# Joining the two maps of a differential attention ahead of the transposes, and projecting the first token tile within the attention's last steps

## Chip, cores, metric

One core of a Trainium2 chip. The metric is the device time of one execution in microseconds (us); less is better. The kernel before takes 1071.84 us, the median of 3 runs (1071.44 to 1075.18).

## What is computed

Two transformer layers on 256 tokens of width 1024, with four SwiGLU feed-forward stages (hidden width 2816), all matrices in float32. The first layer has a sparse attention with gates; the second one has the differential attention that the change is about:

```python
def diff_mixer(x, k1, k2, v, w_q, lq1, lk1, lq2, lk2, subln_g, w_out, positions, lambda_init):
    q = (x @ w_q).reshape(B, S, 2, H, Dh) * (Dh ** -0.5)          # H = 8 heads, Dh = 64
    q1, q2 = partial_rope(q[:, :, 0], positions), partial_rope(q[:, :, 1], positions)
    lam = exp(sum(lq1 * lk1)) - exp(sum(lq2 * lk2)) + lambda_init
    ...
    a = softmax(q1 @ k1) - lam * softmax(q2 @ k2)                 # causal
    o = a @ v                                                     # v has 128 columns per head
    o = rms_norm(o, subln_g) * (1.0 - lambda_init)
    return o.reshape(B, S, D_MODEL) @ w_out
```

Then comes a layer norm of `alpha * x + f`, and the last feed-forward stage.

## The kernel before, in words

Tokens lie in two tiles of 128. Each matrix product is made of three passes (`three`, L1191 to L1195): weights and activations are split into a high part (rounded) and a low part (the rest), and hi*hi, hi*lo and lo*hi are summed in PSUM. Weights come in units of 128 x 2048, four slots in a ring: the sync queue loads a unit into `raw` once the low split of the unit four back is done (`lo_ready`), ScalarE writes the high part (L575), VectorE the low part (L781); GpSimd does both for a few units (L502, L503), in quarters. The order on each engine is written out by hand; engines wait on semaphores only, so whatever is queued behind a wait stands still.

The stage of the change: after the query projection `diff_q` (units n0 to n0+3) keys and queries are turned by TensorE into `trb` (two banks in turn), copied by ScalarE or VectorE into `dks` and `dqs`. The queries of the second token tile pass VectorE (L1102), GpSimd's rope (L488 to L491), ScalarE (L603) and VectorE (L808), and are turned late, within the loop (`LATE_PARTS`).

Then 12 jobs run in a loop of steps (`job_steps`), software-pipelined: step i has the scores of job i, the transposes of job i-2, the values of job i-3. Jobs 0 to 3 are of token tile 0, two heads each; 4 to 11 of tile 1, one head each. Four heads make a turn: turns end with jobs 1, 3, 7, 11. The score banks are `acc` 0, `acc` 1 and `aux` 0, in rotation. For each job TensorE makes both maps (L1375 to L1377), VectorE the maxima (L930), ScalarE the exponentials with their sums (L664) into `probs`, TensorE turns four blocks (L1252), ScalarE copies them (L589), and TensorE multiplies by v into `acc` 2 for the first map and `acc` 3 for the second (L1396). At the end of a turn VectorE scales both results by the inverse sums and lambda (L1134 to L1138), subtracts, squares, sums (L1151 to L1154), GpSimd takes the inverse root (L557), VectorE scales again (L1161, L1162). TensorE turns the two halves of tile 0's result in steps 10 and 11 (`TILE0_DONE`).

Behind the loop `out_stage` projects: tile 0 (48 matmuls into `acc` 0 and 1) with tile 1's transposes ahead of its last unit, then tile 1 with the transposes of tile 0's normed rows ahead of its last unit. The four units of the projection (`diff_out`, n0+4 to n0+7) are split by GpSimd (three) and by ScalarE and VectorE (the last, behind the loop). VectorE norms tile 0 (L822 to L835), splits two units of the last feed-forward stage, tile 0's activations, another unit, norms tile 1, splits the fourth unit. The norm's weights are loaded by GpSimd (L475) into `norm_gb`, whose space `probs` shares, so behind the last transposes of the loop.

Of the kernel before, what the change touches and what calls it, by code (L numbers as in the profile page):

```python
# [89 lines left out]
TILE0_DONE = {"nsa": (14, 15), "diff": (10, 11)}  # L90
# [115 lines left out]
def build_program(nc, x_in, const, squares_in, w_gates, w_ups, w_downs, ln_g, ln_b, w_in, w_out_a,  # L206
                  cmp_pos, cmp_w1, cmp_b1, cmp_w2, w_kv, w_q, lambdas, subln_g, w_out_b, out):
    with ExitStack() as ctx:
# [38 lines left out]
        rms = sb("rms", [P, 2, 4, 4])  # L247
# [56 lines left out]
        score_bank = [acc[:, 0], acc[:, 1], aux[:, 0]]  # L304

# [46 lines left out]
        pool_step = sem("pool_step")  # L352
        rms_ready = sem("rms_ready")
        rms_pow = sem("rms_pow")
# [96 lines left out]
        def _(pool):  # L451
# [40 lines left out]

            def split_units(n0, n1):

                for n in range(n0, n1):
                    slot, (k, c) = n % SLOTS, unit_shape(n)
                    pool.wait_ge(raw_in[slot], 16 * (n // SLOTS + 1))
                    pool.wait_ge(unit_used, n - SLOTS + 1)
                    for q in range(4):
                        part = slice(q * k * c // 4, (q + 1) * k * c // 4)  # L500
                        hi = w_hi[:, slot, part]
                        link(pool.tensor_copy(hi, raw[:, slot, part]))  # L502
                        ins = pool.tensor_tensor(w_lo[:, slot, part], raw[:, slot, part], hi.bitcast(F32),  # L503
                                                 ALU.subtract)
                    ins.then_inc(lo_ready, 1)
                    pool.wait_ge(lo_ready, n + 1)
                    pool.sem_inc(hi_ready, 1)
# [46 lines left out]
            split_units(UNIT_OF["diff_out"], UNIT_OF["diff_out"] + 2)  # L554
            for k in range(len(DIFF_TURNS)):
                pool.wait_ge(rms_ready, k + 1)
                pool.tensor_tensor(rms[:, 1, k, :], rms[:, 0, k, :], half_pow[:], ALU.pow).then_inc(rms_pow, 1)  # L557
                if k == 1:
                    split_units(UNIT_OF["diff_out"] + 2, UNIT_OF["diff_out"] + 3)
                if k == len(DIFF_TURNS) - 2:  # L560
                    load_norm(4)
# [6 lines left out]
        def _(act):  # L568
# [85 lines left out]
            def exps(kind, jobs, i, base):  # L654

                _, tok, heads, _ = jobs[i]
                width = P * (tok + 1)
                act.wait_ge(max_ready, base + i + 1)
# [3 lines left out]
                for h in heads:  # L662
                    for m in range(2):
                        ins = act.activation(probs[:, i % 3, k * width:(k + 1) * width],  # L664
                                             score_bank[i % 3][:, k * width:(k + 1) * width], ACT.Exp,
                                             bias=neg_max[:, i % 3, k:k + 1],
                                             accum_out=sums[:, tok, m, h:h + 1])
                        k += 1
                ins.then_inc(exp_done, 1)

            def copy_p(kind, j):
                copy_turned(("p", kind, j), turned_probs[:, j % 2].rearrange("p (k c) -> p k c", c=P))

# [62 lines left out]
            act.activation(lam[:, 0:2], lam[:, 0:2], ACT.Exp).then_inc(lam_exp, 1)  # L736

# [3 lines left out]
            for part in (0, 2):  # L741
                copy_heads(("kr", "diff"), 1, part, dks[:, 0])
            for tok in range(TOKS):
# [5 lines left out]
            for i, sc, tr, pv in job_steps(DIFF_JOBS):  # L749
                if tr:  # L750
                    copy_p("diff", i - 2)
                for part in LATE_PARTS["diff"].get(i, ()):
                    copy_heads(("qr", "diff"), 1, part, dqs)
                if sc:
                    exps("diff", DIFF_JOBS, i, len(NSA_JOBS))
                if i in TILE0_DONE["diff"]:
                    x_high("diff_o", 0, [TILE0_DONE["diff"].index(i)])
            act.wait_ge(lo_ready, n0 + 7)
            split_units(n0 + 7, n0 + 8)
# [9 lines left out]
        def _(dve):  # L769
# [155 lines left out]
            def maxima(jobs, i, base):  # L925
# [4 lines left out]
                dve.tensor_reduce(neg_max[:, i % 3, 0:maps],  # L930
# [736 lines left out]
```

## Time and profile before

| | us |
|---|---|
| median of 3 runs | 1071.84 |
| the profiled execution | 1070.39 |
| its span, first to last instruction | 1068.3 |
| TensorE busy, share of the span | 1033.2 (97%) |
| VectorE busy | 596.3 (56%) |
| ScalarE busy | 460.7 (43%) |
| GpSimd busy | 125.1 (12%) |

The mean granted clock of TensorE is 0.997 of full speed. The busy shares are means over stages with different limits; the stage of the change lies between 803 and 882 us of the span. Busy time of TensorE is modelled, since matmuls overlap.

### The profile page before, as it was taken

How to read it: one execution, taken by the hardware profiler on the slowest of the kernel's cores; microseconds unless marked ns; L12 is line 12 of the kernel's file. 1: busy time of each engine (PE TensorE's matmuls, PEld its weight loads, DVE VectorE, ACT ScalarE, POOL GpSimd, SP SyncE). 2: the span in 40 equal slices, each digit the busy share in tenths (PEclk: the TensorE clock that was granted, in tenths of full speed). 3: DMA queues.
4: the chain of work that ended last, by engine and by line, in shares of the span. 5: the costliest groups of instructions: out<-in, count | busy, mean ns of one | idle time of the engine just before them, and what ended most of it. 6: DMA issues, size and time to landing. Idle time of an engine off the chain costs nothing.

```text
span 1068.3 us, 13273 instructions
## 1 busy us (share of the span) xinstructions
PE 1033.2 (97%) x5334; PEld 868.8 (81%) x5334; DVE 596.3 (56%) x543; ACT 460.7 (43%) x568; POOL 125.1 (12%) x157
## 2 busy tenths in 40 slices
PE   7999999999999999999999999999997899999997
PEld 6888888889898788898878888888876778888885
DVE  4455543854755754462575544554666884455444
ACT  4555432333773454452434334433436444454430
POOL 1000000232911100000012000000017510000001
PEclk9999999999999999999999999999999999999999
DMA  9656545470311665454447654463522246446531
GB/s 348 220 175 213 206 169 188 138 257 2 110 50 45 234 216 204 166 179 176 158 160 261 218 188 157 158 236 126 209 99 69 90 159 235 157 160 212 179 118 40
DMA packets 78652, 178.51 MB, mean 167 GB/s; under 512 B 2992, under 2 KB 12352, under 8 KB 78608
## 3 DMA queue, kind: packets, MB, share of 16 engines
q1 hardware_dynamic: 76128, 169.16, 45.5%
q0 software_dynamic: 2480, 8.72, 2.5%
q8 instruction: 33, 0.54, 0.2%
q14 instruction: 11, 0.09, 0.0%
HBM read 176.82 MB, written 1.05 MB: 167 GB/s over the span
## 4 chain that ended last, share of the span: by engine, by line
PE 82%; DVE 13%; POOL 3%; ACT 1%; DMA 1%; issue 1%; SPq 0%; POOLq 0%; DVEq 0%; ACTq 0%
PE acc L1193 24%; PE acc L1195 24%; PE acc L1194 24%; DVE w_lo L781 4%; PE trb L1252 4%; PE acc L1396 2%; POOL rstd L480 1%; DVE stats L827 1%; DVE x L835 1%; DVE y L822 1%; PE acc L1375 1%; DMA raw<-ffn_w_gate 1%; DVE neg_max L930 1%; DVE xt_lo L791 1%; PE aux L1445 1%
## 5 line engine op out<-in xcount | busy, mean ns | idle before, releaser
L781 DVE TENSOR_TENSOR w_lo<-raw,w_hi 128x2048 fp32r<-128x2048 f32 (+1 forms) x153 | 348.7, 2283 | 217.4 <-ACT w_hi L575 217.4
L575 ACT ACTIVATE w_hi<-raw 128x2048 fp32r<-128x2048 f32 (+1 forms) x153 | 291.7, 1908 | 259.0 <-PE acc L1195 252.1
L1193 PE MATMUL acc<-w_hi,xt_hi 128*128 128x512 f32 (+1 forms) x992 | 378.8, 382 | 6.0 <-DVE w_lo L781 4.6
L1195 PE MATMUL acc<-w_hi,xt_lo 128*128 128x512 f32 (+1 forms) x992 | 371.9, 375 | 0.0
L1194 PE MATMUL acc<-w_lo,xt_hi 128*128 128x512 f32 (+1 forms) x992 | 371.4, 374 | 0.0
L1193 PEld LDWEIGHTS acc<-w_hi,xt_hi 128*128 128x128 f32 x992 | 186.9, 188 | 41.0 <-DVE w_lo L781 6.5
L1195 PEld LDWEIGHTS acc<-w_hi,xt_lo 128*128 128x128 f32 x992 | 186.7, 188 | 34.2
L1194 PEld LDWEIGHTS acc<-w_lo,xt_hi 128*128 128x128 f32 x992 | 187.1, 189 | 31.4
L1193 PE MATMUL acc<-w_hi,ht_hi 128*128 128x512 f32 x352 | 139.4, 396 | 0.0
L1195 PE MATMUL acc<-w_hi,ht_lo 128*128 128x512 f32 x352 | 138.9, 395 | 0.0
L1194 PE MATMUL acc<-w_lo,ht_hi 128*128 128x512 f32 x352 | 138.9, 395 | 0.0
L480 POOL TENSOR_SCALAR rstd<-mean_var 128x1 f32<-128x1 f32 x12 | 15.2, 1268 | 796.0 <-DVE mean_var L829 787.9
L1195 PEld LDWEIGHTS acc<-w_hi,ht_lo 128*128 128x128 f32 x352 | 66.3, 188 | 15.5
L1193 PEld LDWEIGHTS acc<-w_hi,ht_hi 128*128 128x128 f32 x352 | 66.3, 188 | 15.0
L1194 PEld LDWEIGHTS acc<-w_lo,ht_hi 128*128 128x128 f32 x352 | 66.3, 188 | 15.0
L619 ACT ACTIVATE ht_hi<-trb 128x512 f32 (+2 forms) x48 | 26.7, 556 | 109.1 <-PE trb L1252 109.1
L851 DVE TENSOR_TENSOR ht_lo<-trb,ht_hi 128x512 f32 (+2 forms) x48 | 30.5, 642 | 72.7 <-ACT ht_hi L619 72.7
L615 ACT ACTIVATE y<-acc 128x512 f32<-128x512 f32 (+1 forms) x48 | 27.0, 563 | 73.3 <-PE acc L1195 73.3
L846 DVE SCALAR_TENSOR_TENSOR y<-y,acc 128x512 f32<-128x512 f32 (+1 forms) x48 | 30.7, 639 | 45.4 <-ACT y L615 45.4
L583 ACT ACTIVATE xt_hi<-trb 128x512 fp32r<-128x512 f32 x32 | 17.7, 596 | 64.4 <-PE trb L1252 64.4
L503 POOL TENSOR_TENSOR w_lo<-raw,w_hi 128x512 fp32r<-128x512 f32 x28 | 37.8, 1349 | 2.2
L1252 PE MATMUL trb<-id_r,y 128*128 128x128 f32 x200 | 30.5, 272 | 3.8 <-POOL y L525 1.7
(176 smaller groups left out, 735.0 us busy)
## 6 DMA issues: line engine op xcount, KB each, us to landing
raw<-ffn_w_gate SPq DMA_DIRECT2D x44, 1024.0 KB, 5.2
raw<-ffn_w_up SPq DMA_DIRECT2D x44, 1024.0 KB, 5.3
raw<-ffn_w_down SPq DMA_DIRECT2D x44, 1024.0 KB, 5.0
raw<-w_kv SPq DMA_DIRECT2D x8, 1024.0 KB, 5.8
raw<-w_in SPq DMA_DIRECT2D x6, 1024.0 KB, 5.7
raw<-w_out_a SPq DMA_DIRECT2D x4, 1024.0 KB, 7.1
raw<-w_q SPq DMA_DIRECT2D x4, 1024.0 KB, 5.3
raw<-w_out_b SPq DMA_DIRECT2D x4, 1024.0 KB, 4.9
```

The costliest lines, as they stand in the source:

```text
L480: link(pool.tensor_scalar(rstd[:, tok, 0:1], mean_var[:, tok, 1:2], EPS, None, ALU.add))
L503: ins = pool.tensor_tensor(w_lo[:, slot, part], raw[:, slot, part], hi.bitcast(F32), ALU.subtract)
L575: act.activation(w_hi[:, slot, 0:k * c], raw[:, slot, 0:k * c], ACT.Copy).then_inc(hi_ready, 1)
L615: act.activation(sil[:, tok, 0:c], acc[:, 2 * tok, 0:c], ACT.Silu).then_inc(silu_done, 1)
L619: act.activation(ht_hi[:, bass.ds(4 * g, k), tok * P:(tok + 1) * P], trb[:, bank, 0:k * P].rearrange("p (k c) -> p k c", c=P), ACT.Copy).t ...
L781: dve.tensor_tensor(w_lo[:, slot, 0:k * c], raw[:, slot, 0:k * c], w_hi[:, slot, 0:k * c].bitcast(F32), ALU.subtract).then_inc(lo_ready, 1)
L846: dve.scalar_tensor_tensor(h_nat[:, tok, 0:c], sil[:, tok, 0:c], 0.5, acc[:, 2 * tok + 1, 0:c], ALU.mult, ALU.mult).then_inc(acc_free, 1)
L851: dve.tensor_tensor(ht_lo[:, bass.ds(4 * g, k), tok * P:(tok + 1) * P], trb[:, bank, 0:k * P].rearrange("p (k c) -> p k c", c=P), ht_hi[:, ...
L1193: pe.matmul(out_ap, s_hi, hi, start=first, stop=False)
L1194: pe.matmul(out_ap, s_hi, lo, start=False, stop=False)
L1195: return pe.matmul(out_ap, s_lo, hi, start=False, stop=last)
L1252: ins = pe.transpose(trb[:, bank, j * P:(j + 1) * P], b, ident)
```

## The change

VectorE joins the two maps of a job right after the exponentials: `first += second * share`, where `share` is -lambda times the first sum over the second sum. Only the joined map is turned, copied and multiplied by v, so a job has two blocks in place of four, and its result is the difference up to a factor (the first sum), which the root mean square norm takes up: EPS is multiplied by the squared sum. The second map's exponentials are written back to their score bank. The scores of a job now wait for the join of the job three back (two back from job 10 on, where the banks are `aux` 0 and 1 only). ScalarE squares and sums a turn's result from PSUM, VectorE combines (`diff_sums`), GpSimd takes the root, VectorE scales from PSUM (`diff_norm`, four operations of 128 columns). `acc` 2 and 3 hold turns in alternation.

The projection of tile 0 is cut into eight pieces of six matmuls (`diff_out_piece`): pieces 0 to 4 stand in steps 10 to 13, 5 and 6 behind the loop, then tile 1's transposes, then piece 7. Units 0 and 1 of the projection are split by ScalarE and VectorE in pieces between the key copies, units 2 and 3 by GpSimd, unit 3 in two halves between the roots; the load of the norm's weights comes behind the last root. On VectorE the last key copy comes ahead of `diff_queries_out(1)` (L1102), and the low split of the second tile's queries (L808) behind the maxima of job 0.

The core of the diff (the functions that fall away stand above):

```diff
-TILE0_DONE = {"nsa": (14, 15), "diff": (10, 11)}
+TILE0_DONE = {"nsa": (14, 15), "diff": (7, 9)}
+DIFF_NORM_STEP = {0: 6, 1: 8, 2: 12}
+DIFF_OUT_STEPS = {10: (0,), 11: (1,), 12: (2, 3), 13: (4,)}
...
+        diff_bank = [score_bank[i % 3] for i in range(9)] + [aux[:, 1], aux[:, 0], aux[:, 1]]
...
-            split_units(UNIT_OF["diff_out"], UNIT_OF["diff_out"] + 2)
-            for k in range(len(DIFF_TURNS)):
+            n = UNIT_OF["diff_out"] + 2
+            def diff_root(k):
                 pool.wait_ge(rms_ready, k + 1)
...
+                pool.tensor_tensor(rms[:, 2, k, :], rms[:, 1, k, :], half_pow[:], ALU.pow).then_inc(rms_pow, 1)
+            pool.wait_ge(beside_ready, 8)
+            pool.wait_ge(lo_ready, n)
+            split_unit(n)
+            diff_root(0)
+            split_unit(n + 1, range(2))
+            diff_root(1)
+            split_unit(n + 1, range(2, 4))
+            diff_root(2)
+            diff_root(3)
+            load_norm(4)
...
+                bank = diff_bank[i] if kind == "diff" else score_bank[i % 3]
...
-                        ins = act.activation(probs[:, i % 3, k * width:(k + 1) * width],
-                                             score_bank[i % 3][:, k * width:(k + 1) * width], ACT.Exp,
+                        s = bank[:, k * width:(k + 1) * width]
+                        p = s if kind == "diff" and m else probs[:, i % 3, k * width:(k + 1) * width]
+                        ins = act.activation(p, s, ACT.Exp,
...
+            def copy_joined(j):
+                t = TURN_OF["p", "diff", j]
+                act.wait_ge(tr_full, t + 1)
+                act.activation(turned_probs[:, j % 2, 0:2 * P], trb[:, t % 2, 0:2 * P], ACT.Copy).then_inc(
+                    tr_free[t % 2], 1)
+            def squares_of(turn):
+                act.wait_ge(turn_full, len(NSA_TURNS) + turn + 1)
+                for k in range(4):
+                    ins = act.activation(branch[0][:, k * DIFF_V:(k + 1) * DIFF_V],
+                                         acc[:, 2 + turn % 2, k * DIFF_V:(k + 1) * DIFF_V], ACT.Square,
+                                         accum_out=rms[:, 0, turn, k:k + 1])
+                ins.then_inc(squares_summed, 1)
...
+            split_units(n0 + 4, n0 + 5)
             for part in (0, 2):
                 copy_heads(("kr", "diff"), 0, part, dks[:, 0])
             split_beside(6)
             for part in (0, 2):
                 copy_heads(("kr", "diff"), 1, part, dks[:, 0])
+                split_parts(n0 + 5, (part, part + 1))
...
                 if sc:
                     exps("diff", DIFF_JOBS, i, len(NSA_JOBS))
+                if tr:
+                    copy_joined(i - 2)
+                if i > 3:
+                    for part in LATE_PARTS["diff"].get(i, ()):
+                        copy_heads(("qr", "diff"), 1, part, dqs)
+                if pv >= 0 and DIFF_JOBS[pv][3]:
+                    squares_of(DIFF_JOBS[pv][0])
                 if i in TILE0_DONE["diff"]:
                     x_high("diff_o", 0, [TILE0_DONE["diff"].index(i)])
-            act.wait_ge(lo_ready, n0 + 7)
-            split_units(n0 + 7, n0 + 8)
...
+            split_parts(n0 + 4, (0, 1))
+            copy_heads("kr", 0, 1, dks[:, 0])
+            split_parts(n0 + 4, (2, 3))
+            copy_heads("kr", 0, 3, dks[:, 0])
             split_beside(6)
...
+            copy_heads("kr", 1, 1, dks[:, 0])
+            copy_heads("kr", 1, 3, dks[:, 0])
+            split_parts(n0 + 5, (0,))
+            copy_heads("ks", 0, 1, dks[:, 1])
+            split_parts(n0 + 5, (1,))
+            copy_heads("ks", 0, 3, dks[:, 1])
             copy_heads("ks", 1, 1, dks[:, 1])
+            copy_heads("ks", 1, 3, dks[:, 1])
             diff_queries_out(1)
-            copy_heads("ks", 1, 3, dks[:, 1])
             for part in (1, 3):
                 copy_heads("qr", 0, part, dqs)
-            split_beside(7)
-            def diff_read(turn):
+            split_parts(n0 + 5, (2, 3))
...
+            def join_maps(i):
+                _, tok, heads, _ = DIFF_JOBS[i]
+                width = P * (tok + 1)
+                hs = slice(heads[0], heads[-1] + 1)
+                dve.wait_ge(exp_done, len(NSA_JOBS) + i + 1)
+                link(dve.reciprocal(share[:, 1, hs], sums[:, tok, 1, hs]))
+                link(dve.scalar_tensor_tensor(share[:, 0, hs], sums[:, tok, 0, hs], lam[:, 3:4], share[:, 1, hs],
+                                              ALU.mult, ALU.mult))
+                for k, h in enumerate(heads):
+                    first = probs[:, i % 3, 2 * k * width:(2 * k + 1) * width]
+                    second = diff_bank[i][:, (2 * k + 1) * width:(2 * k + 2) * width]
+                    ins = dve.scalar_tensor_tensor(first, second, share[:, 0, h:h + 1], first, ALU.mult, ALU.add)
+                ins.then_inc(maps_joined, 1)
+            def diff_sums(turn):
                 tok, g = DIFF_TURNS[turn]
...
+                first_sums = sums[:, tok, 0, 4 * g:4 * g + 4]
+                link(dve.scalar_tensor_tensor(rms[:, 1, turn, :], first_sums, EPS, first_sums, ALU.mult, ALU.mult))
+                dve.wait_ge(squares_summed, turn + 1)
+                dve.scalar_tensor_tensor(rms[:, 1, turn, :], rms[:, 0, turn, :], 1.0 / DIFF_V, rms[:, 1, turn, :],
+                                         ALU.mult, ALU.add).then_inc(rms_ready, 1)
+            def diff_norm(turn):
                 tok, g = DIFF_TURNS[turn]
...
+                o, to = acc[:, 2 + turn % 2], dq[:, tok, g * 512:(g + 1) * 512]
                 dve.wait_ge(rms_pow, turn + 1)
...
+                for k in range(4):
+                    at = slice(k * DIFF_V, (k + 1) * DIFF_V)
+                    ins = dve.scalar_tensor_tensor(to[:, at], o[:, at], rms[:, 2, turn, k:k + 1], sub_g[:], ALU.mult,
+                                                   ALU.mult)
+                ins.then_inc(turn_mixed, 1)
...
+                    maxima(DIFF_JOBS, i, len(NSA_JOBS), diff_bank[i])
+                if i == 0:
+                    split_beside(7)
+                if i and i - 1 < len(DIFF_JOBS):
+                    join_maps(i - 1)
+                if i <= 3:
+                    for part in LATE_PARTS["diff"].get(i, ()):
+                        copy_heads("qr", 1, part, dqs)
+                for turn in range(len(DIFF_TURNS) - 1):
+                    if i == DIFF_NORM_STEP[turn]:
                         diff_norm(turn)
                 if pv >= 0 and DIFF_JOBS[pv][3]:
-                    diff_read(DIFF_JOBS[pv][0])
+                    diff_sums(DIFF_JOBS[pv][0])
                 if i in TILE0_DONE["diff"]:
                     x_low("diff_o", 0, [TILE0_DONE["diff"].index(i)])
...
+            diff_norm(len(DIFF_TURNS) - 1)
...
+            def diff_values(j):
+                turn_no, tok, heads, last = DIFF_JOBS[j]
+                if j == 0:
+                    pe.wait_ge(acc_free, e + 1)
+                elif DIFF_JOBS[j - 1][3] and turn_no >= 2:
+                    pe.wait_ge(turn_mixed, len(NSA_TURNS) + turn_no - 1)
+                copied("p", "diff", j)
+                k = 0
+                for h in heads:
+                    for kb in range(tok + 1):
+                        ins = pe.matmul(acc[:, 2 + turn_no % 2, (h % 4) * DIFF_V:(h % 4 + 1) * DIFF_V],
+                                        turned_probs[:, j % 2, k * P:(k + 1) * P],
+                                        v_b[:, kb, h * DIFF_V:(h + 1) * DIFF_V], start=(kb == 0), stop=(kb == tok))
+                        k += 1
+                if last:
+                    ins.then_inc(turn_full, 1)
+            def diff_out_piece(kt):
+                n = UNIT_OF["diff_out"] + kt // 2
+                if kt == 0:
+                    pe.wait_ge(exp_done, len(NSA_JOBS) + 8)
+                    pe.wait_ge(maps_joined, 8)
+                if kt % 4 == 0:
+                    copied("x", "diff_o", 0, kt // 4)
+                pe.wait_ge(lo_ready, n + 1)
+                for c in range(2):
+                    cols = slice(c * 512, (c + 1) * 512)
+                    ins = three(acc[:, c], xt_hi[:, kt, 0:P], xt_lo[:, kt, 0:P], weights(w_hi, n)[:, kt % 2, cols],
+                                weights(w_lo, n)[:, kt % 2, cols], kt == 0, kt == KT - 1)
+                if kt == KT - 1:
+                    finish(0, ins)
...
                     for tok, part in parts:
                         copied("ks", "diff", tok, part)
                 if sc:
-                    scores(DIFF_JOBS, i, base, lambda h, m: dqs[:, 8 * m + h],
+                    if i >= 3:
+                        pe.wait_ge(maps_joined, i - 1 - (i < 10))
+                    scores(DIFF_JOBS, i, diff_bank[i], lambda h, m: dqs[:, 8 * m + h],
                            lambda h, m, part: dks[:, part, 8 * m + h])
+                for kt in DIFF_OUT_STEPS.get(i, ()):
+                    diff_out_piece(kt)
                 if tr:
-                    turn_p("diff", i - 2, base)
+                    pe.wait_ge(maps_joined, i - 1)
+                    _, tok, heads, _ = DIFF_JOBS[i - 2]
+                    turn(("p", "diff", i - 2), [probs[:, (i - 2) % 3, j * P:(j + 1) * P]
+                                                for j in ((0, 1) if tok else (0, 2))])
                 for part in LATE_PARTS["diff"].get(i, ()):
                     turn_heads(("qr", "diff"), 1, part, 7)
                 if pv >= 0:
-                    values("diff", DIFF_JOBS, pv,
-                           lambda h, m, kb: v_b[:, kb, h * DIFF_V:(h + 1) * DIFF_V], DIFF_V, diff_first, 4)
+                    diff_values(pv)
                 if i in TILE0_DONE["diff"]:
                     half = TILE0_DONE["diff"].index(i)
                     pe.wait_ge(turn_mixed, len(NSA_TURNS) + half + 1)
                     turn_wide(("x", "diff_o", 0), dq[:, 0, :], [half])
-            out_stage("diff_out", "diff_o")
+            for kt in (5, 6):
+                diff_out_piece(kt)
+            pe.wait_ge(turn_mixed, len(NSA_TURNS) + len(DIFF_TURNS))
+            turn_wide(("x", "diff_o", 1), dq[:, 1, :])
+            diff_out_piece(7)
+            group(1, FILL_OF["diff_out", 0, 1], UNIT_OF["diff_out"], range(4), rows_unit(xt_hi, xt_lo, KT),
+                  {3: lambda: turn_x("diff_out", 0)}, ("x", "diff_o", 1))
             ffn_stage("ffn3", lambda: turn_x("diff_out", 1), ("x", "diff_out"), False)
```

## Rows read from the trace of the kernel before

**Rows 1.** Windows: busy time of each engine, granted clock (PEclk), over the loop.
```profile
core 0: us, PE busy (x) PEld busy (x) DVE busy (x) ACT busy (x) POOL busy (x), PEclk, DMA share, GB/s
807.40:843.30 35.90, 27.87 (x246) 26.10 (x245) 29.52 (x46) 23.35 (x82) 27.50 (x27) 1.00 0.21 64
```
**Rows 2.** Chain that ended last: start us, us on the chain, engine, tile, line.
```profile
803.38 1.23 DVE k_nat L1102
...
810.91 2.90 ACT norm_gb L664 x16
...
859.17 1.23 DVE y L822
...
881.63 0.50 PE acc L1193
```
**Rows 3.** Timeline of TensorE: start us, us, line, operation, idle time before it.
```profile
805.35 1.06 PE L1252 MATMUL trb<-id_r,y 128*128 128x128 f32 x8 [1.57 <-DVE dks L814]
...
817.26 0.47 PE L1375 MATMUL acc<-dks,dqs 128*128 128x256 f32 x2 [0.79 <-ACT dqs L589]
...
817.62 0.48 PE L1375 MATMUL acc<-dks,dqs 128*128 128x256 f32 x2
...
818.89 1.06 PE L1396 MATMUL acc<-v_b,y 128*128 128x128 f32 x8
...
843.29 0.63 PE L1252 MATMUL trb<-id_r,norm_gb 128*128 128x128 f32 x4 [2.15 <-DVE xt_lo L791]
...
858.75 0.39 PE L1195 MATMUL acc<-w_hi,xt_lo 128*128 128x512 f32 x1
858.97 0.39 PE L1193 MATMUL acc<-w_hi,xt_hi 128*128 128x512 f32 x1
```
**Rows 4.** Timeline of VectorE, in the loop.
```profile
808.40 1.88 DVE L808 TENSOR_TENSOR xt_lo<-k_nat,xt_lo 128x1024 fp32r<-128x1024 f32 x1 [0.19 <-ACT xt_lo L603]
810.20 1.27 DVE L930 TENSOR_REDUCE neg_max<-acc 128x4 f32<-128x512 f32 x2
...
819.04 0.98 DVE L1135 TENSOR_SCALAR share<-share,lam 128x4 f32<-128x4 f32 x1
...
826.36 0.23 DVE L1135 TENSOR_SCALAR share<-share,lam 128x4 f32<-128x4 f32 x1
```
**Rows 5.** ScalarE: timeline, and one row of the groups by form (mean ns).
```profile
784.61 1.28 ACT L736 ACT_TABLE_LOAD   x1
...
826.25 0.47 ACT L664 ACTIVATE norm_gb<-acc,neg_max 128x256 f32<-128x256 f32 x1 [1.94 <-DVE neg_max L930]
...
827.17 0.59 ACT L589 ACTIVATE y<-trb 128x512 f32<-128x512 f32 x1
...
L619 ACT ACTIVATE ht_hi<-trb 128x256 fp32r<-128x256 f32 x8 | 3.0, 375 | 14.4 <-PE trb L1252 14.4
```
**Rows 6.** VectorE's groups by form: busy us, mean ns of one, idle before.
```profile
L1015 DVE TENSOR_TENSOR cs<-aux,cst 128x256 f32<-128x256 f32 x2 | 0.8, 416 | 1.3 <-PE aux L1475 1.3
...
L781 DVE TENSOR_TENSOR w_lo<-raw,w_hi 128x2048 fp32r<-128x2048 f32 x14 | 31.8, 2286 | 13.6 <-ACT w_hi L575 13.6
...
L1094 DVE TENSOR_TENSOR y<-lam_in 128x128 f32<-128x128 f32 x1 | 0.3, 281 | 0.0
```
**Rows 7.** Timeline of GpSimd: a quarter's subtraction, and an inverse root.
```profile
818.73 1.27 POOL L503 TENSOR_TENSOR w_lo<-raw,w_hi 128x512 fp32r<-128x512 f32 x1
...
842.63 1.01 POOL L557 TENSOR_TENSOR rms<-rms,half_pow 128x4 f32<-128x4 f32 x1 [1.55 <-DVE rms L1154]
```
**Rows 8.** Line L475, the loads of the norm's weights: issue to landing.
```profile
DMA to landing us min/median/max: 4.1/5.0/9.9
```
**Rows 9.** Windows of 2 us, columns as in rows 1.
```profile
826.00:828.00 2.00, 0.03 (x1) 0.03 (x1) 1.93 (x6) 1.51 (x5) 0.73 (x1) 1.00 1.01 379
...
842.00:844.00 2.00, 0.71 (x7) 0.74 (x8) 1.45 (x5) 0.04 (x1) 1.01 (x1) 1.00 0.86 229
844.00:846.00 2.00, 2.00 (x12) 2.00 (x11) 0.00 (x0) 2.00 (x2) 1.19 (x2) 0.52 0.81 311
```

## What I expect of the change, and why

> **What bounds the kernel now.** I read the busy times stage by stage first, then the chain of work that ended last, then the timelines of the engines. The windows show where time can be had at all: in the loop over the twelve differential jobs TensorE is busy 27.87 of 35.90 us and VectorE 29.52, ScalarE and GpSimd less [rows 1]. No engine is full there; a handful of in-order engines wait for each other. The change doesn't touch the feed-forward stages, which make up most of the kernel. So everything is won or lost between 803 and 882 us.
>
> The chain tells which instant counts. It runs through VectorE's L1102 at 803.38, through the loop, through tile 0's projection, and from 859.17 (L822, the norm of tile 0) on it is VectorE again, up to 881.63, where TensorE resumes after waiting for weight splits [rows 2]. Behind 859.17 nothing changes but its start, so **the gain is how much earlier the norm of tile 0 starts**. Its condition is that tile 0's 48 projection matmuls are done; they run just ahead of tile 1's first at 858.97 [rows 3].
>
> **The change, part by part.**
>
> *Ahead of the loop.* The last key copy on VectorE moves from behind L1102 to ahead of it. In before it makes TensorE idle 1.57 us ahead of the query transposes at 805.35 [rows 3]. Of two more weight units split on ScalarE and VectorE (units 0 and 1 of the projection) all but half a unit falls into waits for transposes, which I cost at nothing; without that cover it would be 0.57 us a quarter (2.286 for a unit) [rows 6]. The sync queue's order of loads stays; the first loads of the last feed-forward stage, which wait for these splits, only come sooner. The half unit on VectorE comes after the query copies (L1102 ends at 804.6, the copy behind it frees the bank for the last query transposes, and their copy ends near 806.6) and beside GpSimd's rope; I allow 1.6 us for its two quarters. The first maxima then start at 808.2, against 810.20 [rows 4], since the split of L808 now comes behind them. They give 0.69 us; the first exponentials start near 808.95, also later than ScalarE's own half of that split, which ends by 808.40 [rows 4]. Gain so far: 2 us against 810.91 [rows 2].
>
> *Prices in the loop.* A maxima is 0.63 (two in 1.27) [rows 4]. Exponentials: sixteen instructions for eight 128-wide ones take 2.90, so a job of tile 0 takes 1.45; a job of tile 1 takes 0.92 (826.25 to 827.17) [rows 2, 5]. That half of them is written to PSUM isn't shown; I take the same price. The narrower copy of turned weights is 0.375 and occupies about 0.35 [rows 5]. Scores of a tile-1 job take two times 0.36 (817.26 to 817.62) and end some 0.2 later; two transposes are half of 0.63, two value matmuls a quarter of 1.06 [rows 3]. A join is a reciprocal and a scalar step of some 0.2 each, as the uncontended 0.23 of L1135 [rows 4], and then one 256-wide operation (0.416) or two 128-wide ones (0.28, the second overlapping) [rows 6]: about 0.9. Four 128-wide norm operations come to 0.9.
>
> *GpSimd's share.* While GpSimd splits a unit, small VectorE operations wait for it: the same L1135 takes 0.98 beside a GpSimd subtraction begun at 818.73, and 0.23 alone [rows 4, 7]. Each of the joins has one such scalar step. GpSimd now starts its unit at 810.2, after the split of L808, for some 8 us, and has two half units later. I charge 0.5 us to joins 0, 1, 2 and 7 (joins 5 and 6 have slack); bounds 0 and 1.3 us each, the length of one GpSimd operation.
>
> *The new wait.* For each turn ScalarE squares 4 heads, and VectorE waits inside the sums, with the next maxima queued behind; and ScalarE has nothing to do until those maxima. Square isn't in the trace. Exp is 0.36 with its accumulator read (2.90 by eight); a plain copy, twice as wide and without that read, takes 0.375 [rows 2, 5]. My estimate is 0.30, between 0.25 and 0.36: 1.2 us a turn. In the steps below VectorE waits 0.5 to 2 us for them, three times; this is what keeps the loop from running at VectorE's own pace.
>
> *Laid end to end.* Step 1: maxima to 810.75, join 0 to 812.1. Step 2: maxima to 812.8, exponentials to 814.2, join 1 to 814.1, query copy to 814.75. Step 3: maxima to 815.35, join 2 to 816.7, the second late query copy to 817.3. Scores 4 need that copy: 817.35, where before has 817.26 [rows 3]. **The 2 us won at the start are gone by step 4.** Step 4: maxima to 819.0, exponentials to 820.0, then on ScalarE a copy, a late query copy and the squares to 822.1; sums to 822.35. Step 5: maxima to 822.95, join 4 to 823.8. Step 6: exponentials 824.8 to 825.75, copy, squares to 827.3, sums to 827.55. Step 7: maxima to 828.15, exponentials to 829.15, copy and first x split to 830.7. Step 8: maxima to 831.3, join 7 to 832.7, norm to 833.5. Step 9: maxima to 834.1, second x split to 836.7. Step 10: maxima to 837.3, exponentials to 838.3, copy, squares to 839.9, sums to 840.15. Step 11: maxima to 840.8, exponentials to 841.8.
>
> *The projection in the loop.* A piece is six matmuls, each 0.23 behind the other (858.75 to 858.97) [rows 3]: 1.37 us. Piece 0 (step 10) and piece 1 (step 11) fit while VectorE and ScalarE finish: TensorE is through step 11 at 840.7. From there TensorE is the bound: pieces 2 and 3 to 843.45, transposes and values to 843.85, piece 4 to 845.2, the last transposes, copy and values to 846.45 (half of the value matmuls and transposes are gone, which is why five pieces fit). Then squares to 847.65, sums to 847.9, GpSimd's root 1.01 [rows 7] with its hand-overs to 849.0, norm to 849.95. Pieces 5 and 6 cover this up to 849.0; TensorE waits 1 us, turns tile 1 by 850.9, and piece 7 ends at 852.4. The norm of tile 0 starts at 852.45. **Gain: 859.17 - 852.45 = 6.7 us.**
>
> *Behind it.* The norm weights are loaded by GpSimd only after the last root, now behind it in its queue: issued from 849.0, landed after 4.1 to 5.0 us [rows 8], so by 854.6 with the second issue; needed 2.8 us after the norm starts, at 855.3. It just fits. A later landing would delay VectorE's chain one for one.
>
> **Sum.** The profiled execution took 1070.39 us (span 1068.3), 1.45 below the median of the runs, 1071.84. 1070.39 - 6.7 = 1063.7 for the profiled one, **1065.1 us** against the median.
>
> **The rivals.**
>
> [...]
>
> *GpSimd blocks nothing.* If the scalar steps of the joins slip between its operations, 2 us come back, and shorter squares add 0.5: 1062.6. For it: L1135 took 0.23 in one instance. Against: it took 0.98 in another.
>
> *Square needs its own table.* Then each turn costs ScalarE a load for Square and, but for the last, one back for Exp: seven of 1.28 us [rows 5], 9.0 us, all in the stretch in which VectorE waits for squares or for the next exponentials: 1065.1 + 9.0 = 1074.1, slower than before. It decides from six loads on (7.7 us, over the 6.7 won). For it: a change from another function to Exp did bring the load at 784.61. Against: ScalarE's copies alternate with Exp in the loop, and no load stands there. [...]
>
> *Norm weights late, or GpSimd blocking at its upper bound.* 3 us are lost: 1068.1.
>
> **How the numbers follow.** The forecast holds with 0.45, the clock rival with 0.22, GpSimd blocking nothing with 0.15, the late weights or full blocking with 0.13, the table with 0.05. A measurement of this kernel can tell about 0.5% (5.4 us) from no change, so 1066.5 is the border: the forecast lies below it in about four cases of five, given 1.5 us of doubt in its fifteen steps, the clock rival in two of five. Faster: 0.36 + 0.09 + 0.15 = 0.60; slower by over 0.5%: 0.05, mostly the table with its loads also delaying TensorE; same: 0.35. The range goes from 1061.0 (no blocking, the shortest squares, a step or two shorter) to 1070.0 (low clock and full blocking together); the table lies outside.
>
> **What would show it.** The first maxima near 808.2; scores 4 no earlier than in before; VectorE idle ahead of the last scalar operation of the sums, with ScalarE's squares as releaser, three times; pieces back to back from step 11 on; about 1 us of wait ahead of tile 1's transposes; the norm of tile 0 near 852.5, and the rest of the kernel shifted as a whole. Table loads between Exp and Square, a granted clock near 0.5 in the pieces, or VectorE waiting for the norm weights would make it wrong.

## The result and the profile after

The changed kernel takes 1069.35 us, the median of 8 runs (1065.43 to 1071.28), against 1073.98 for 8 runs of the kernel before: a ratio of 0.996 (95% interval 0.9941 to 0.9979). The forecast was 1065.1, a ratio of 0.9937 to the 1071.84 of the first three runs. So 6.7 us were forecast and 4.6 came, and, as will be seen, for the larger part not from where the forecast looked.

First where the time went. The profiled execution took 1069.49 us, span 1067.6. The starts of VectorE's norm of a tile (`y<-x,acc`) mark the ends of stages. Here are two of them in the kernel before, and the anchor of the stage of the change, the last row pass (`x<-y,rstd`) of tile 1 ahead of it; the norm of tile 0 at 859.17 stands in [rows 2]:

```profile
189.34 1.22 DVE L822 SCALAR_TENSOR_TENSOR y<-x,acc 128x1024 f32<-128x1024 f32 x1 [6.85 <-PE acc L1195]
...
336.49 1.22 DVE L822 SCALAR_TENSOR_TENSOR y<-x,acc 128x1024 f32<-128x1024 f32 x1 [1.28 <-PE acc L1195]
...
779.49 1.28 DVE L835 SCALAR_TENSOR_TENSOR x<-y,rstd,norm_gb 128x1024 f32<-128x1024 f32 x1 [0.84 <-POOL rstd L481]
```

VectorE's timeline after, the same lines with four of the loop between them:

```profile
188.40 1.22 DVE L872 SCALAR_TENSOR_TENSOR y<-x,acc 128x1024 f32<-128x1024 f32 x1 [6.68 <-PE acc L1257]
...
339.60 1.22 DVE L872 SCALAR_TENSOR_TENSOR y<-x,acc 128x1024 f32<-128x1024 f32 x1 [1.28 <-PE acc L1257]
...
781.13 1.28 DVE L885 SCALAR_TENSOR_TENSOR x<-y,rstd,norm_gb 128x1024 f32<-128x1024 f32 x1 [0.84 <-POOL rstd L488]
...
810.54 0.68 DVE L980 TENSOR_REDUCE neg_max<-acc 128x4 f32<-128x512 f32 x1
...
824.79 0.16 DVE L1214 SCALAR_TENSOR_TENSOR rms<-rms 128x4 f32<-128x4 f32 x1 [1.92 <-ACT y L705]
...
833.94 1.08 DVE L1200 SCALAR_TENSOR_TENSOR share<-sums,lam,share 128x1 f32<-128x1 f32 x1
...
844.91 0.16 DVE L1214 SCALAR_TENSOR_TENSOR rms<-rms 128x4 f32<-128x4 f32 x1 [3.60 <-ACT y L705]
...
859.14 1.22 DVE L872 SCALAR_TENSOR_TENSOR y<-x,acc 128x1024 f32<-128x1024 f32 x1
```

Read as differences, after against before (a negative number is a gain):

| stretch | change, us |
|---|---|
| to the first norm, 189.34 (first feed-forward stage) | -0.94 |
| on to 336.49 (first attention) | +4.05 |
| on to the anchor, 779.49 (two feed-forward stages; 443.00 to 441.53) | -1.47 |
| on to the norm of tile 0, 859.17 [rows 2] (the stage of the change; 79.68 to 78.01) | -1.67 |
| on to the end of the span (the last feed-forward stage; 209.13 to 208.46) | -0.67 |

The stage of the change gains 1.67 us, not 6.7. Three stretches with no changed instruction gain 3.1 together (0.16 of it ahead of the first feed-forward stage), and a fourth loses 4.05. Times of the stage are given below as microseconds behind the anchor, since the shifts ahead of it would hide it: the norm of tile 0 was forecast at 72.96 (852.45 - 779.49) and came at 78.01, 5.05 late.

Within the stage TensorE's timeline after and the windows show where:

```profile
814.04 0.69 PE L1314 MATMUL trb<-id_r,norm_gb 128*128 128x128 f32 x2 [1.91 <-DVE norm_gb L1205]
...
820.19 0.48 PE L1432 MATMUL acc<-dks,dqs 128*128 128x256 f32 x2 [0.34 <-DVE dqs L864]
...
835.60 0.44 PE L1314 MATMUL trb<-id_r,norm_gb 128*128 128x128 f32 x2 [1.90 <-DVE norm_gb L1205]
...
839.43 0.78 PE L1255 MATMUL acc<-w_hi,xt_hi 128*128 128x512 f32 x1
...
844.35 0.47 PE L1255 MATMUL acc<-w_hi,xt_hi 128*128 128x512 f32 x1
```

Windows of 2 us after, columns as in [rows 1]:

```profile
812.00:814.00 2.00, 0.14 (x2) 0.00 (x0) 1.93 (x7) 1.71 (x10) 1.43 (x2) 0.83 0.89 298
814.00:816.00 2.00, 1.96 (x10) 1.96 (x11) 1.92 (x6) 1.94 (x12) 1.92 (x3) 0.50 0.54 207
816.00:818.00 2.00, 2.00 (x13) 2.00 (x13) 0.56 (x2) 0.40 (x3) 1.92 (x3) 0.50 0.00 0
...
834.00:836.00 2.00, 0.40 (x4) 0.40 (x5) 1.97 (x5) 1.17 (x5) 1.01 (x1) 1.00 0.00 0
836.00:838.00 2.00, 1.14 (x9) 0.71 (x7) 1.93 (x7) 0.79 (x3) 0.00 (x0) 0.81 0.85 222
838.00:840.00 2.00, 1.93 (x7) 1.65 (x8) 0.99 (x3) 0.99 (x4) 0.00 (x0) 0.50 0.79 306
840.00:842.00 2.00, 2.00 (x6) 1.54 (x5) 1.24 (x5) 1.02 (x4) 0.00 (x0) 0.50 0.00 0
```

Twice TensorE idles 1.9 us for a join (L1205), and then the granted clock is 0.50 for some 7 us: from 813 to 820 and from 837 to 844. Such a drop is called a fall below. The second fall takes the scores of job 10 and piece 0 with it: that piece lasts 2.7 us (839.43 to 842.13). In the profiled execution before, the clock fell once in this stage, to 0.52 from 844 to 846, at the end of the loop [rows 9]. Besides, VectorE waits for the squares (L705), up to 3.60 us with the next maxima behind. Three causes are thus to be told apart: that the falls of the clock took the gain (theory 1 in the first seven experiments), that the waits between VectorE and ScalarE hold the loop, whatever the clock does (theory 2), and what shortens stages which nobody touched (theories A and B in the last four).

### The profile page after: what moved, and what is told of

It is laid out like the page before. It is cut to its first block, busy times and chain, and to the rows that moved or that the text cites. A ratio compares the mean times of both kernels' runs of the same rounds, so it can differ in the third digit from the quotient of the medians.

```text
span 1067.6 us, 13192 instructions
## 1 busy us (share of the span) xinstructions
PE 1031.0 (97%) x5262; PEld 866.7 (81%) x5262; DVE 594.5 (56%) x577; ACT 463.6 (43%) x602; POOL 115.1 (11%) x149
## 4 chain that ended last, share of the span: by engine, by line
PE 81%; DVE 12%; POOL 2%; issue 1%; ACT 1%; DMA 1%; SPq 0%; POOLq 0%; DVEq 0%; ACTq 0%
PE acc L1255 24%; PE acc L1257 24%; PE acc L1256 24%; PE trb L1314 4%; DVE w_lo L831 4%; PE acc L1453 2%; DMA raw<-ffn_w_up 1%; POOL rstd L487 1%; PE acc L1432 1%; DVE stats L877 1%; DVE x L885 1%; DVE y L872 1%; DVE neg_max L980 1%; ACT w_hi L594 1%; PE aux L1502 1%
## 5 line engine op out<-in xcount | busy, mean ns | idle before, releaser
L509 POOL TENSOR_TENSOR w_lo<-raw,w_hi 128x512 fp32r<-128x512 f32 x24 | 32.1, 1337 | 1.9
```

## Experiments

Each is set against the kernel before; "norm" is the norm of tile 0 behind the anchor (before 79.68, after 78.01, forecast 72.96), "below 0.9" the 2 us windows of the loop in which the granted clock is below 0.9.

**1. Fill the idle time.** Small matmuls of the identity go into the half of `aux` that is free up to job 9:

```diff
+                for _ in range({2: 24, 5: 10, 6: 10, 7: 10, 8: 10, 9: 24}.get(i, 0)):
+                    pe.matmul(aux[:, 1, 0:P], id_bf[:], id_bf[:], start=True, stop=True)
                 if sc:
```

> The changed kernel with 88 matmuls added that nobody reads (128x128 bf16, into aux 1 while it is free): 24 ahead of the scores of job 2, 10 ahead of those of jobs 5 to 8, 24 ahead of job 9. They stand ahead of scores that are early, so that TensorE works through the stretches in which it stood idle when its clock fell. [...]

**2. Take the wait for squares off VectorE.** The sums of turns 0 to 2 come one step later, when ScalarE has long squared:

```diff
-                if pv >= 0 and DIFF_JOBS[pv][3]:
-                    diff_sums(DIFF_JOBS[pv][0])
+                if pv >= 1 and DIFF_JOBS[pv - 1][3]:
+                    diff_sums(DIFF_JOBS[pv - 1][0])
...
+            diff_sums(len(DIFF_TURNS) - 1)
             diff_norm(len(DIFF_TURNS) - 1)
```

> The changed kernel with VectorE's sums of a turn one step later, behind the next maxima and join, so that these no longer stand behind the wait for ScalarE's squares. Theory 1 (clock): the waits for squares shrink from 1.9 and 3.6 us to under 0.5, but both falls of the clock stay; 0 to 2 us are won, ratio 0.994 to 0.996. Theory 2 (waits): 3 us or more are won, ratio 0.993 or less.

**3. Both edits.**

> Both edits: the idle stretches of TensorE filled, and the sums one step later. Theory 1: as the filled kernel alone or up to 2 us below it, 0.990 to 0.992. Theory 2: as the late sums alone.

**4. The join alone, the pieces behind the loop.**

```diff
-DIFF_OUT_STEPS = {10: (0,), 11: (1,), 12: (2, 3), 13: (4,)}
+DIFF_OUT_STEPS = {}
...
-            for kt in (5, 6):
+            for kt in range(7):
```

> The changed kernel with pieces 0 to 4 of tile 0's projection moved behind the loop: the joined maps alone. By my sum the five pieces in the loop are worth 6.85 us less what the loop's end gives back, some 4 us, at full clock. Theory 1: since pieces 0 and 1 run at half speed in the loop and TensorE is emptier without any, the norm of tile 0 starts 1 to 3 us later than in the changed kernel, ratio 0.997 to 0.999. Theory 2: 4 us or more later, ratio 1.000.

| | median us | ratio (95%) | norm | below 0.9 |
|---|---|---|---|---|
| 1 fill | 1064.59 | 0.9922 (0.9903 to 0.9941) | 75.85 | 820 to 824 |
| 2 sums late | 1063.37 | 0.9912 (0.9894 to 0.9931) | 74.95 | 810 to 818, 834 to 838 |
| 3 both | 1066.36 | 0.9933 (0.9913 to 0.9954) | 74.85 | 818 to 822 |
| 4 join alone | 1067.64 | 0.9959 (0.9944 to 0.9975) | 78.80 | 810 to 818, 834 to 846 |

For run 1 theory 1 had the norm 4 to 5 us sooner than in the change, theory 2 under 1.5: it met neither. Run 2 met the number of theory 2. Both suspects cost: filling gains 2.16 us of the stage, late sums 3.06. They don't add up (74.85). Part of the reason is in the trace of the first run: it has a fall of its own (0.50 from 820 to 822) at step 4, where TensorE waits 1.82 us for the late query copy.

```profile
818.76 0.48 PE L1432 MATMUL acc<-dks,dqs 128*128 128x256 f32 x2 [1.82 <-DVE dqs L864]
```

The fourth run says what the pieces are worth within the loop as the change has it, with both falls: 0.79 us (78.80 to 78.01), less than either theory's number (1 to 3, or 4 and more). Of its pieces only piece 0 runs slow in the loop, 2.7 us; piece 1 starts at 844.35, with the clock back at 1.00, and takes 1.47. The third run's stage is that of the second, as theory 2 expected. Its ratio is worse though the stage is no longer; the stretches ahead of the stage vary by more than that (last section).

**5 and 6. Fill that place as well**, with the sums where the change has them, and late:

```diff
+                if i == 4:
+                    for _ in range(24):
+                        pe.matmul(aux[:, 1, 0:P], id_bf[:], id_bf[:], start=True, stop=True)
                 if i in (4, 8):
```

> The changed kernel with 112 small matmuls of the identity into the unused half of aux: the 88 of the first filled run and 24 more ahead of the wait for the late query copies at step 4, where that run's TensorE still idled 1.82 us and its clock fell to 0.50. The sums stay where the change put them. Theory 1 (the falls of the clock took the gain): no stretch of the loop below 0.9, tile 0's normalization at 74.5 to 75.0 us behind VectorE's last row pass of tile 1 (75.85 with one fall left, 78.01 with two), ratio 0.989 to 0.992. Theory 2 (the waits between VectorE and ScalarE hold the loop): clock up as well, but the normalization stays at 75.6 to 76.0, ratio 0.992 to 0.993.

> The same 112 small matmuls, and VectorE's sums of turns 0 to 2 one step later. If the clock and the wait for the squares are the two causes and nothing else is missing but the late start (0.7 us), the normalization of tile 0 comes at 73.3 to 74.0 us behind VectorE's last row pass of tile 1 (forecast 72.96), ratio 0.988 to 0.991. If the gains overlap, as they did with one fall left (74.85 with both edits, 74.95 with the sums alone), it stays at 74.6 to 74.9 and the ratio at 0.991 to 0.993: then something else holds the loop.

**7. The same in the kernel before**, where its TensorE idles ahead of the last transposes and values: 20 matmuls in step 12, 30 in step 13, `aux[:, 1]` as above.

> The kernel before, with 20 small matmuls ahead of the values of step 12 and 30 ahead of the last transposes of step 13, where its TensorE idles 1.50 and 2.15 us; its clock falls to 0.52 just behind. Theory 1: the granted clock of 844 to 848 us is 0.95 or more, the last values take 1.9 us in place of 3.34, tile 0's normalization comes 1.2 to 1.8 us earlier (at about 78.1 us behind VectorE's last row pass of tile 1), ratio 0.997 to 0.999. Theory 2 (the clock is hidden): the values are faster, but the normalization moves by less than 0.5 us, ratio 1.000.

| | median us | ratio (95%) | norm | below 0.9 |
|---|---|---|---|---|
| 5 full fill | 1063.25 | 0.9921 (0.99 to 0.9941) | 75.07 | none |
| 6 full fill, sums late | 1061.30 | 0.9909 (0.9886 to 0.9931) | 73.20 | none |
| 7 before, filled | 1072.74 | 1.0008 (0.9989 to 1.0027) | 79.53 | 806 to 818 |

With no fall left the norm stands at 75.07, as theory 1 has it within 0.1: **the two falls cost 2.94 us** (78.01 - 75.07) where the sums stand as in the change. With the sums late too it stands at 73.20, another 1.87. That is within 0.24 of the forecast, but by luck, since the forecast was for a kernel without this edit. The two gains overlap: with late sums the falls cost 1.75 (74.95 - 73.20), and late sums gain 3.06 with falls and 1.87 without, so 1.2 us can be put down to either. At the second fall, with the clock at 0.50, the squares start 3.22 us behind the exponentials of job 10 (840.43 to 843.65), and VectorE waits 3.60 us for them; in run 5, at 1.00, they start 1.18 behind (837.19 to 838.37), and it waits 1.55.

The falls go with the edit in every kept execution: runs 2, 4 and 9, whose gaps aren't filled, fall at the same two places as the change (run 9 from 810 to 818 and from 834 to 842), and runs 5, 6 and 10 nowhere in the loop. VectorE's timeline in run 6, anchor and norm:

```profile
777.08 1.29 DVE L885 SCALAR_TENSOR_TENSOR x<-y,rstd,norm_gb 128x1024 f32<-128x1024 f32 x1 [0.84 <-POOL rstd L488]
...
850.28 1.22 DVE L872 SCALAR_TENSOR_TENSOR y<-x,acc 128x1024 f32<-128x1024 f32 x1
```

Windows of run 5, at the place of the first fall, columns as in [rows 1]; the clock stays at 1.00:

```profile
812.00:814.00 2.00, 1.52 (x16) 1.41 (x15) 1.93 (x6) 1.78 (x9) 1.92 (x3) 1.00 0.24 91
814.00:816.00 2.00, 2.00 (x27) 1.99 (x28) 1.93 (x4) 1.69 (x9) 1.92 (x3) 1.00 0.04 8
```

Run 7 settles little: the old fall behind the loop is gone (the last 16 value matmuls take 2.01 us in place of 3.34), but in this execution the clock fell at the loop's start instead, and the norm moved by 0.15. Neither theory's number for the ratio is told from 1. Runs 8 and 11 below have the loop of the kernel before as well, and their clock falls from 826 to 830 and 838 to 844, and from 810 to 814 and 828 to 832. Wherever it falls, the norm of that loop lies between 79.53 and 80.04. No kept execution of it is without a fall, so what the kernel before would gain at full clock stays open.

**8. One buffer of the change alone.** The feed-forward stages that gained have the same instructions in both kernels. What differs is where their buffers lie: `rms` got a third plane, which moves `ht_hi`, `ht_lo` and all others allocated behind it by 64 bytes in each partition. In the kernel before, without anything else:

```diff
-        rms = sb("rms", [P, 2, 4, 4])
+        rms = sb("rms", [P, 3, 4, 4])
```

> The kernel before with one buffer changed: rms has three planes in place of two, as in the changed kernel, of which nothing uses the third. All buffers allocated behind it (k_nat, v_b, ht_hi, ht_lo, dqs, dks) move by 64 bytes in each partition. The reason: in the changed kernel each of the four feed-forward stages is about 0.75 us shorter than before (from the first xt_lo of the stage to its first norm 167.69 us before, 166.91 after) though their instructions are the same, and the down projection's passes with ht take 390 to 394 ns in place of 394 to 396. Theory A (the place of the buffers does it): those passes become 390 to 394 ns, the first stage 166.9 us, four times 0.75 us are gained, ratio 0.997. Theory B (something else in the changed program does it): the stage stays at 167.7 us, ratio 1.000.

**9. The changed kernel with `[P, 4, 4, 4]`**, another 64 bytes.

> The changed kernel with four planes in rms, so that the buffers behind it move by another 64 bytes (128 against the kernel before). Theory A, if the place counts by 128 bytes: the first feed-forward stage is back at 167.7 us, and the ratio about 0.003 above that of the changed kernel, 0.998 to 1.000. Theory A, if any other place than that of the kernel before is as good: 166.9 us and a ratio of 0.995 to 0.997. Theory B (the place is nothing to it): 166.9 us as well. The loop of the change is not touched: tile 0's normalization at 76 to 78.5 us behind VectorE's last row pass of tile 1, as its clock falls.

**10 and 11. Run 6, and the kernel before, with four planes.**

> The changed kernel with the 112 small matmuls, the sums one step later, and rms of four planes, so that the buffers behind it lie 128 bytes further than in the kernel before. If the gains are separate (place 0.0069 to 0.0031 less from the run with four planes against the changed kernel, loop 4.8 us from 78.01 to 73.20), the first feed-forward stage takes 166.5 us, the normalization of tile 0 comes at 73.2 us behind VectorE's last row pass of tile 1, and the ratio is 0.986 to 0.989. If the place and the loop share the gain, 0.990 to 0.992.

> The kernel before with four planes in rms: the buffers behind it move by 128 bytes and nothing else changes. If the place does it, the first feed-forward stage takes 166.5 us as in the changed kernel with four planes (167.69 before, 166.98 with three planes), the ratio is 0.993 to 0.996, and the changed kernel with four planes (0.9931) is no more than 0.003 better than this one: so much is the change of the loop worth with its falls of the clock. If the loop were what gained, the ratio is 0.998 or more.

"First feed-forward" is the time from the `xt_lo` pass at 21.65 before (21.49 after) to the first norm.

| | median us | ratio (95%) | first feed-forward | norm |
|---|---|---|---|---|
| before | | | 167.69 | 79.68 |
| after | 1069.35 | 0.996 (0.9941 to 0.9979) | 166.91 | 78.01 |
| 8 before, three planes | 1067.77 | 0.9955 (0.9939 to 0.9971) | 166.98 | 80.04 |
| 9 after, four planes | 1065.19 | 0.9931 (0.9914 to 0.9949) | 166.46 | 78.00 |
| 10 run 6, four planes | 1060.41 | 0.9878 (0.9851 to 0.9905) | 166.54 | 73.22 |
| 11 before, four planes | 1066.85 | 0.9937 (0.9916 to 0.9958) | 166.55 | 79.58 |

The groups by form of TensorE over the first down projection (144 to 188 us) show it in the durations: before, run 8, run 11.

```profile
L1194 PE MATMUL acc<-w_lo,ht_hi 128*128 128x512 f32 x64 | 25.2, 394 | 0.0
L1193 PE MATMUL acc<-w_hi,ht_hi 128*128 128x512 f32 x63 | 24.9, 396 | 0.0
L1195 PE MATMUL acc<-w_hi,ht_lo 128*128 128x512 f32 x63 | 24.9, 395 | 0.0
```

```profile
L1193 PE MATMUL acc<-w_hi,ht_hi 128*128 128x512 f32 x65 | 25.3, 389 | 0.0
L1195 PE MATMUL acc<-w_hi,ht_lo 128*128 128x512 f32 x64 | 25.2, 394 | 0.0
L1194 PE MATMUL acc<-w_lo,ht_hi 128*128 128x512 f32 x64 | 25.1, 392 | 0.0
```

```profile
L1193 PE MATMUL acc<-w_hi,ht_hi 128*128 128x512 f32 x65 | 25.4, 391 | 0.0
L1195 PE MATMUL acc<-w_hi,ht_lo 128*128 128x512 f32 x65 | 25.3, 389 | 0.0
L1194 PE MATMUL acc<-w_lo,ht_hi 128*128 128x512 f32 x64 | 24.9, 389 | 0.0
```

Theory A held in runs 8, 10 and 11. Run 9 met neither of its two forms, as 128 bytes are better still than 64 (166.46, where 166.9 or 167.7 were expected). Run 8 shows the gain in the other stages too: from the norm behind the first attention to the anchor it takes 441.58 us, before 443.00, and behind the norm of tile 0 it takes 0.9 less. With the 0.71 of the first stage that is 3.0 us, about as much as these stretches gained in the changed kernel.

A plane that is never read makes the kernel before as fast as the changed one: 0.9955 against 0.996 (each against the kernel before in its own series). With four planes in both, 0.9937 against 0.9931. So the change as written, with its falls of the clock, is worth what its stage shows at the same place of the buffers, 1.6 to 2 us (with three planes 80.04 to 78.01, with four 79.58 to 78.00), which these ratios don't tell from nothing. With the fill and the late sums it is worth 6.4 us with four planes (79.58 to 73.22 in the stage, medians 1066.85 to 1060.41), and run 10 beats both kernels: 1.2% under the kernel before.

## Why the prediction was wrong

**The step that failed is the gain of the stage**, "859.17 - 852.45 = 6.7 us": it measured 1.67. Of the 5.05 us that are missing, 2.94 went to falls of the clock, which the sum put at nothing, and 2.1 to steps that cost more than their price at full clock.

**The scope was too narrow.** "Everything is won or lost between 803 and 882 us" rested on code that the change leaves alone. The place of its buffers changed, and that gave 3.1 us in the four feed-forward stages (0.94 + 1.47 + 0.67), nearly twice what the stage gave. By stages 1.67 + 3.1 = 4.8 us were gained, and the medians differ by 4.6 (1073.98 - 1069.35). This sum leaves out the 4.05 us of the first attention. The profiled execution before has no fall there and lies 3.6 us under its median (1070.39 to 1073.98), the one after has falls there and lies at its median (1069.49 to 1069.35); that the medians hold such falls on both sides is likely, but not shown.

**The loop was costed at full clock throughout.** The clock rival of the chances, that the granted clock falls in the loop, came true, with 0.22 against the forecast's 0.45. The range's upper end, 1070.0, has 1.8 us for a low clock on top of the 1068.1 of full blocking. No run shows this term; the two falls took 2.94 us. One came ahead of piece 0, behind the wait for join 7, the other at the wait for join 0. The gaps of TensorE at these two waits are 1.90 and 1.91 us long. In before it idled 2.28 us ahead of 827.97, with 0.03 us busy from 826 to 828 at a clock of 1.00 [rows 9], and stayed at 1.00 up to 844: the length of one gap doesn't tell. Some 14 us at a granted clock of 0.50 delayed the norm by 2.94.

In runs 5, 6 and 10, with matmuls that nobody reads in the gaps, the granted clock of the loop stayed at 1.00 in every window of 2 us.

**What is left of the 5.05 us at full clock, 2.1 us,** is lost at two places, the start and the end; between them the errors even out. Against run 5 (behind the anchor, forecast first): first maxima 28.7 and 29.4, maxima 4 38.9 and 39.5, maxima 11 60.7 and 61.2, last sums done 68.4 and 70.2, transposes of tile 1 70.5 and 72.5.
- *The start.* 2 us were to be won, 1.3 were (30.71 to 29.41). The two quarters on VectorE took 1.54, as priced (1.6). What failed is that the other weight splits were costed at nothing. ScalarE's split of a whole unit and VectorE's first quarters stand ahead of the first key copies: ScalarE's first copy starts 11.22 us behind the anchor, 9.80 before, and TensorE waits for it. By the first transposes of the second tile's queries TensorE is 0.8 late (24.50, 23.69 before). The timelines after, ScalarE and TensorE:

```profile
790.52 1.92 ACT L594 ACTIVATE w_hi<-raw 128x2048 fp32r<-128x2048 f32 x1 [2.80 <-PE acc L1257]
792.35 0.58 ACT L608 ACTIVATE dks<-trb 128x512 fp32r<-128x512 f32 x1
...
793.07 0.63 PE L1314 MATMUL trb<-id_r,dqs 128*128 128x128 f32 x4 [0.36 <-ACT dks L608]
```

  "Gone by step 4" held, and more than that: scores 4 start at 39.06 after and 38.51 in run 5, where before has 37.77.
- *Waits for squares.* Forecast 0.5 to 2 us, three times; in run 5 1.91, 0 and 1.55, after 1.92, 0 and 3.60. Four squares take 1.15 us (843.65 to 844.80), one starting some 0.25 behind the other, against 1.2 priced. At full clock the size was right but for the one that is missing, and the forecast took the wait as given; runs 5 and 6 show that 1.87 us of it were avoidable.
- *The end.* Behind the maxima of job 11 the forecast has 12.3 us to the norm, run 5 has 13.9. TensorE is the bound from the scores of job 10 on, where the forecast has it from the end of step 11, and is through step 11 at 62.3 in place of 61.2. Pieces take 1.38 to 1.48 in place of 1.37; the rest lies in the hand-overs between values, squares, root and transposes, each a few tenths over its price.
- *GpSimd's blocking.* 0.5 us each on joins 0, 1, 2 and 7 was charged, 2 us. The 0.23 that was taken as L1135 alone stands beside GpSimd's root (825.71 to 826.74); after, the scalar step L1200 takes 0.22 with GpSimd idle (821.94). It takes 0.22 to 0.30 in joins 0 to 3, 0.89 in join 5 and 1.08 in join 7, these two beside GpSimd subtractions begun at 826.71 and 833.75: about 1.6 us over the 0.23. In run 5 it takes 1.32 in join 2, 0.88 in join 5 and 1.08 in join 7: some 2.6 us over it. Which joins it meets moves with the loop. The 1.08 at join 7 lie within the 1.90 us gap ahead of the second fall. The rival "GpSimd blocks nothing" is out.

**What held.** Exponentials into PSUM cost no more than into SBUF (0.44 against 0.47 of 256 columns). No table load stands in the loop, where ScalarE runs Exp, Copy and Square in turn (none between 787.51, the end of the last one, and 881 us after), so the rival of the table is out. TensorE waits 1.00 us ahead of tile 1's transposes, as forecast. The norm weights are issued at 855.35, and no wait of VectorE for them follows.

The time still fell within the forecast's range, by luck: two errors of opposite sign met, 5.05 us too much from the stage, and 3.1 us from buffers that it had not looked at. Its first choice, faster by over 0.5%, was wrong: 0.4% came.

## What to carry to other kernels

Where a change leaves TensorE idle in a loop, cost the loop at both granted clocks that were seen here, 1.00 and 0.50. Where a bank is free, matmuls that nobody reads are worth a try in those waits: here 112 of them kept the clock at 1.00 and gained 2.94 us; in the kernel before no gain could be told. Compare the untouched stages of the two traces before crediting a change with its gain: a resized buffer can move others (here 64 bytes took 0.71 us off the first feed-forward stage). An instruction that waits for another engine's reduction belongs a step later if the next step's first operation is queued behind it (here 3.06 us with the falls, 1.87 without).

## What the runs showed that was not expected

- **64 bytes.** Moving the buffers behind `rms` by 64 bytes per partition shortens the first feed-forward stage from 167.69 to 166.98 us, 128 bytes to 166.55, with and without the change. The matmuls that use `ht` last 389 to 394 ns in place of 394 to 396. Why the place matters, and which of the moved buffers it is, was not tried and stays open.
- **The clock also falls in code that nobody touched, and not in every execution.** The first attention, which the change does not touch, took (first norm to the first norm behind it) 147.15 us before, 151.20 after, and 147.1, 148.7 or 150.3 in the other profiled executions. The granted clock goes with it: 147.1 in the four executions whose clock stays at 1.00 there, 148.7 in the six with one stretch of some 3.4 us at 0.50, 150.3 to 151.2 in the three with twice that. Both kinds of kernel are among them: run 6, with the change, has no fall there, and run 11, the kernel before with one buffer changed, has one. In the profiled execution after, stretches there have a granted clock of 0.65 to 0.91. One 4 us line of its windows, the columns as above:

```profile
266.00:270.00 4.00, 4.00 (x29) 4.00 (x29) 2.29 (x4) 2.45 (x12) 3.84 (x5) 0.65 0.01 2
```

  Whether the change has a part in the 4.05 us that this cost was not settled: such falls are in eight of nine profiled executions with the change and in one of four without it. The mean clock over the runs of the kernel before, 0.988 to 0.997, says that its clock falls more in most of them than in the profiled one (0.997), but not where. Such falls are the likely reason why runs of one kernel differ by a few us.
